# First tile's norm, query and search ahead of the other output units, rows multiplied between the first queries

## What was changed

- TensorE: after output unit 3 come four pieces of the sample state, the first tile's transpose, the last piece, the first tile's query and scores, and three of the four groups of key transposes (the first comes after unit 2). Units 4 to 11 follow. Then the first quarter's v rows are multiplied, tiles 1 and 2 are transposed, head 1's query and scores run, and quarters 1 and 2 are multiplied before and between the halves of head 2's query. The third head's query moves from quarters 0 and 1 to 3 and 4, the fourth's by one quarter.
- VectorE: state additions and key copies move along; the choice of the first step's experts follows unit 3, and the dot products of the quarters 0 and 1 and a weighting stand between the additions of units 6, 8 and 9. The second step's choice stands in one piece after quarter 2.
- ScalarE: the diagonals of the first four quarters are made between the norms, transposes and queries; a square root on an unused column is added ahead.
- The key rows get a buffer of their own, apart from the u ring, so GpSimd no longer waits for the key transposes before the gathers; the waits for two stores move to after the first four u rows. PSUM banks of the transposes change.

```diff
@@ -232,7 +232,7 @@
         KEY_BANK = (4, 0, 1, 2)
         DECAY_BANK, TAIL_BANK, K2_BANK = (0, 1, 7), (1, 2, 6), (6, 7, 0)
         Z_BANK, L2_BANK = (7, 6, 2, 0), (1, 2, 0)
-        XT_BANK = [(2, 4), (0, 1), (2, 3)]
+        XT_BANK = [(7, 3), (2, 3), (6, 7)]
         ACC_BANK = (0, 2, 0)
         TURN_BANK = (6, 6, 0)
         oall = aT
@@ -240,7 +240,7 @@
 
         urow = view(0, G, D)
         vrow = view(G * D, G, D)
-        keys_n = view(0, 2 * HP, P)
+        keys_n = view(26880, 2 * HP, P)
         qT = view(26112, 2, TILES * P)
         scores = view(16384, NSTEP, 2, NK)
         keysT = view(21504, 2 * HP, NK)
@@ -263,13 +263,13 @@
 
         pe_beside, act_beside, dve_beside = {}, {}, {}
         for n_, hd_ in enumerate(HEADS[2:]):
-            a_ = 4 * n_
+            a_ = 4 * n_ + (3, 1, 0)[min(n_, 2)]
             for c_ in range(2):
-                pe_beside[a_ + c_, 0] = [("query", hd_, c_, 0)]
-                pe_beside[a_ + c_, 1] = [("query", hd_, c_, 1)]
-                act_beside.setdefault(a_ + c_ + 2, []).append(("query", hd_, c_))
-            pe_beside[a_ + 3, 1] = [("score", hd_)]
-            act_beside.setdefault(a_ + 5, []).append(("score", hd_))
+                for half_ in range(2):
+                    pe_beside.setdefault((a_ + c_, half_), []).append(("query", hd_, c_, half_))
+                act_beside.setdefault(4 * n_ + c_ + (2 if n_ else 4), []).append(("query", hd_, c_))
+            pe_beside.setdefault((4 * n_ + (3 if n_ else 5), 1), []).append(("score", hd_))
+            act_beside.setdefault(4 * n_ + 5, []).append(("score", hd_))
         for i_ in range(2):
             b_ = PER_TILE * (i_ + 1)
             dve_beside[b_] = [("add", i_)]
@@ -546,6 +546,7 @@
 
                 sp.wait_ge(mix_add, 12)
                 sp.wait_ge(xn_ready, TILES)
+                sp.wait_ge(key_T, 4)
                 sp.dma_start(bias_row, row(b_ple_gate, layer)).then_inc(rows_loaded, 16)
                 sp.dma_start(w_proj[:, :, :], w_ple_proj[bass.ds(layer, 1), :, :].rearrange(
                     "o (k p) n -> p (o k) n", p=P)).then_inc(wproj_loaded, 16)
@@ -700,9 +701,8 @@
                 ).then_inc(stored[5], 16)
 
-                for done in stored:
+                for done in stored[0:4]:
                     pool.wait_ge(done, 16)
-                pool.wait_ge(key_T, 4)
                 u_l = peer_u.rearrange("l e d -> (l e) d")
                 v_l = peer_v.rearrange("l e d -> (l e) d")
 
@@ -716,6 +716,9 @@
                         pool.indirect_dma_start(
                             urow[:, n % G, :], None, u_l,
                             bass.IndirectOffsetOnAxis(ap=at, axis=0)).then_inc(u_loaded[n % G], 16)
+                    if q4 == 0:
+                        for done in stored[4:6]:
+                            pool.wait_ge(done, 16)
                     for n in range(Q4 * q4, Q4 * q4 + Q4):
                         at = idx_u[:, step % 3, n % TOPK:n % TOPK + 1]
                         pool.wait_ge(v_free, n + 1)
@@ -976,6 +979,7 @@
                 out_square(1, 2)
                 out_log(1, 2)
                 out_inverse(1, 2)
+                act.activation(rstd[:, 3:4], eps[:, 0:1], ACT.Sqrt)
 
                 def softmax(step):
 
@@ -1016,77 +1020,8 @@
                         act.wait_ge(score_out, 1)
                     act.activation(x_bank, xn[:, i, :], ACT.Copy).then_inc(x_ready, 1)
-                tile_root(0)
-                tile_T(0)
-                first_scores()
-                gather_operand(0)
-                softmax(0)
-                for i in (1, 2):
-                    tile_root(i)
-                for i in (1, 2):
-                    tile_T(i)
...
-                for q4 in range(NQUAD):
+                def expert(q4):
+
                     step, first = q4 // 4, Q4 * q4
                     unit = ident if step < 2 * HP else twin
                     c = slice(first % TOPK, first % TOPK + Q4)
@@ -1101,6 +1036,87 @@
                         act.activation(diag[:, n % G, :], unit[:, :], ACT.Copy,
                                        scale=wgt[:, step % 3, n % TOPK:n % TOPK + 1]
                                        ).then_inc(diag_ready, 1)
+
+                tile_root(0)
+                tile_T(0)
+                first_scores()
+                gather_operand(0)
+                softmax(0)
+                expert(0)
+                for i in (1, 2):
+                    tile_root(i)
+                expert(1)
+                for i in (1, 2):
+                    tile_T(i)
+                expert(2)
+
...
+                query(HEADS[0], 0)
+                query(HEADS[0], 1)
+                score(HEADS[0])
+                softmax(1)
+                query(HEADS[1], 0)
+                expert(3)
+                query(HEADS[1], 1)
+                score(HEADS[1])
...
+                for q4 in range(4, NQUAD):
+                    step = q4 // 4
+                    expert(q4)
                     if q4 % 4 == 0 and step + 1 < NSTEP:
                         softmax(step + 1)
                     dve.tensor_scalar(aT[:, k, :], ps[:, k % 4, 0:TILES * P], par[:, g0:g0 + 1],
                                       None, ALU.mult).then_inc(aT_half, 1)
 
-            def tile_rstd(i, before, own):
+            def tile_rstd(i, before, own, meanwhile=None):
 
                 dve.wait_ge(sq_done, before)
                 dve.tensor_scalar(ssq[:, i:i + 1], ssq[:, i:i + 1], 1.0 / D, EPS, ALU.mult,
                                   ALU.add).then_inc(var_ready, 1)
+                if meanwhile is not None:
+                    meanwhile()
                 dve.wait_ge(std_ready, before)
                 own.after(dve.reciprocal(rstd[:, i:i + 1], rstd[:, i:i + 1]))
                 own.settle()
@@ -1610,13 +1628,23 @@
 
 
                 dve.wait_ge(ds_decayed, 1)
+                def add_state(j):
+
+                    hd, half = j // 2, j % 2
+                    s_ = dSs[:, 4 * half:4 * half + 4, hd, :]
+                    dve.wait_ge(ds_mm, j + 1)
+                    dve.tensor_tensor(s_, s_, bank(j % 3).rearrange("p (b v) -> p b v", b=4),
+                                      ALU.add).then_inc(ds_add, 1)
+
+                def copy_keys(at):
+
+                    dve.wait_ge(key_T, at + 1)
+                    dve.tensor_copy(keysT[:, 4 * at:4 * at + 4, :].rearrange(
+                        "p a b -> p (a b)"), bank(KEY_BANK[at])).then_inc(key_out, 1)
+
+                for j in range(3):
+                    add_state(j)
                 for n in range(12):
-                    for j in (n,) if n < 5 else (5, 6, 7) if n == 5 else ():
-                        hd, half = j // 2, j % 2
-                        s_ = dSs[:, 4 * half:4 * half + 4, hd, :]
-                        dve.wait_ge(ds_mm, j + 1)
-                        dve.tensor_tensor(s_, s_, bank(j % 3).rearrange("p (b v) -> p b v", b=4),
-                                          ALU.add).then_inc(ds_add, 1)
                     i, m = OUT_UNITS[n]
                     t = h[:, i, WCOLS * m:WCOLS * (m + 1)]
                     dve.wait_ge(mix_mm, n + 1)
@@ -1624,28 +1652,49 @@
                                       ).then_inc(mix_add, 1)
                     if n == LAST_UNIT[i]:
 
-                        tile_rstd(i, i + 1, own)
+                        tile_rstd(i, i + 1, own, (lambda: add_state(3)) if i == 0 else None)
                         if i == 0:
                             dve.wait_ge(rows_loaded, 16)
                         dve.scalar_tensor_tensor(xn[:, i, :], h[:, i, :], rstd[:, i:i + 1],
                                                  gain_row[:, :], ALU.mult, ALU.mult
                                                  ).then_inc(xn_ready, 1)
 
-                    for at in {6: (0,), 8: (1, 2, 3)}.get(n, ()):
-                        dve.wait_ge(key_T, at + 1)
-                        dve.tensor_copy(keysT[:, 4 * at:4 * at + 4, :].rearrange(
-                            "p a b -> p (a b)"), bank(KEY_BANK[at])).then_inc(key_out, 1)
-                    if n == 6:
-
+                    if n == 2:
+                        copy_keys(0)
+                    if n == 3:
+
+                        for j in range(4, 8):
+                            add_state(j)
                         dve.sem_inc(u_free, G)
                         for part in range(4):
                             pick_part(0, part, False, picks)
                             pick_part(0, part, True, picks)
-
-                for part in range(2):
+                    if n == 5:
+                        for at in (1, 2, 3):
+                            copy_keys(at)
+                    if n == 6:
+                        dots(0)
+                    if n == 8:
+                        weigh(0)
+                    if n == 9:
+                        dots(1)
+
+                weigh(1)
+                dots(2)
+                weigh(2)
+                for part in range(4):
```

(108 more changed lines are left out.)

## What the kernel has to compute

```python
h = h + o @ w_out                        # the 12 output units: 3 tiles x 4 column blocks
xb = rmsnorm(h, norm_ffn)
q = xb @ w_pq                            # 8 heads, 2 x 128 columns each
s = einsum('thcd,hcnd->thcn', q, keys)   # 128 keys for each half
sv, si = top_k(s, 16)
cand = sv[:, :, 0, :, None] + sv[:, :, 1, None, :]
cv, ci = top_k(cand, 16)                 # 16 experts for each token and head
gate = softmax(cv)
u = u_tab[idx]                           # rows of 1024 floats, gathered from HBM
hid = gelu(einsum('td,thkd->thk', xb, u))
v = v_tab[idx]
h = h + einsum('thk,thkd->td', gate * hid, v)
```

## Baseline

| | us |
|---|---|
| median of 3 runs | 2510.52 (2509.81 to 2511.47) |
| the profiled execution | 2502.38, its span 2500.8 |
| busy in the span: TensorE | 2142.7 (86%) |
| busy: VectorE | 1447.2 (58%) |
| busy: GpSimd | 1316.3 (53%) |
| busy: ScalarE | 692.5 (28%) |
| chain that ended last | TensorE 46%, DMA 28%, GpSimd 11%, VectorE 7% |

### Profiler output for the unedited kernel

One profiled execution on the slowest core, in us unless ns is written; L12 is line 12 of the kernel. 1 busy time (PEld: TensorE's weight loads), 2 busy tenths in 40 slices (PEclk: granted clock), 3 DMA queues, 4 the chain that ended last, 5 costly groups with the idle time before them and its releaser, 6 DMA issues.

```text
span 2500.8 us, 22276 instructions
## 1 busy us (share of the span) xinstructions
PE 2142.7 (86%) x6952; PEld 1219.3 (49%) x6952; DVE 1447.2 (58%) x3602; ACT 692.5 (28%) x1641; POOL 1316.3 (53%) x1387
## 2 busy tenths in 40 slices
PE   7998989889888877789779998898897798787797
PEld 5667664444334433335456686654443344333354
DVE  1445336566676766676315463365666767666763
ACT  3323223222223331223223232222222223312232
POOL 2013136676777777777100131366677777777771
PEclk9998999999889999989889989999899999888998
DMA  7320079999999999999373201799999999999993
GB/s 226 105 83 24 28 272 341 405 404 406 409 409 409 409 409 409 409 407 406 125 205 101 87 20 51 272 344 404 406 406 409 409 409 405 409 409 409 409 392 134
DMA packets 260983, 761.96 MB, mean 305 GB/s; under 512 B 26973, under 2 KB 91413, under 8 KB 260861
## 3 DMA queue, kind: packets, MB, share of 16 engines
q0 software_dynamic: 188480, 686.97, 70.1%
q1 hardware_dynamic: 72380, 73.50, 9.2%
HBM read 751.66 MB, written 8.72 MB: 304 GB/s over the span
## 4 chain that ended last, share of the span: by engine, by line
PE 46%; DMA 28%; POOL 11%; DVE 7%; issue 5%; ACT 2%; SPq 0%; DVEq 0%; ACTq 0%; POOLq 0%
PE ps L1690 45%; DMA arena<-in_peer_u_dram,idx_u 27%; POOL arena L722 6%; POOL arena L716 5%; DVE arena L1294 3%; DMA wring<-in_w_in_dram 1%; ACT arena L1101 1%; PE ps L1706 0%; DVE xn L1630 0%; DVE wgt L1302 0%; ACT xn L999 0%; DVE arena L1568 0%; DVE arena L1555 0%; DMA h<-in_x_sample_dram 0%; DVE arena L1571 0%
## 5 line engine op out<-in xcount | busy, mean ns | idle before, releaser
L1690 PE MATMUL ps<-arena 128*128 128x512 f32 (+5 forms) x3808 | 1423.4, 529 | 271.5 <-ACT arena L1101 249.5
L1690 PEld LDWEIGHTS ps<-arena 128*128 128x128 f32 (+3 forms) x3808 | 671.6, 204 | 972.5 <-issue 903.2
L1294 DVE CUSTOM_DVE_ANT_0 arena<-arena,ps 128x1024 f32<-128x1024 f32 x640 | 779.7, 1221 | 528.4 <-DMA arena<-in_peer_u_dram,idx_u 508.3
L722 POOL DMA_INDIRECT arena<-in_peer_v_dram,idx_u x640 | 608.0, 950 | 297.0 <-PE ps L1690 160.3
L716 POOL DMA_INDIRECT arena<-in_peer_u_dram,idx_u x640 | 607.8, 950 | 273.5 <-issue 174.5
L1690 PE MATMUL ps<-aT,wring 128*128 128x320 f32 (+2 forms) x1344 | 371.6, 432 | 12.2 <-ACT aT L1008 4.9
L1094 ACT ACTIVATE gelu<-hid 128x4 f32<-128x4 f32 x160 | 32.9, 206 | 1103.3 <-DVE hid L1294 1103.2
L1690 PEld LDWEIGHTS ps<-aT,wring 128*128 128x128 f32 x1344 | 254.5, 197 | 135.6 <-issue 45.4
L1690 PE MATMUL ps<-wring,aT 128*128 128x256 f32 x960 | 224.6, 388 | 3.9 <-ACT aT L1066 2.6
L1690 PEld LDWEIGHTS ps<-wring,aT 128*128 128x128 f32 x960 | 182.0, 193 | 51.9 <-issue 25.7
L1101 ACT ACTIVATE arena<-ident,wgt 128x128 f32<-128x128 f32 x512 | 163.4, 390 | 73.8 <-DVE wgt L1302 72.4
(11 more groups left out here) (297 smaller groups left out, 1355.3 us busy)
## 6 DMA issues: line engine op xcount, KB each, us to landing
wring<-in_w_in_dram SPq DMA_DIRECT2D x28, 1024.0 KB, 5.8
wring<-in_w_peer_q_dram SPq DMA_DIRECT2D x18, 1024.0 KB, 11.8
arena<-in_peer_u_dram,idx_u POOLq DMA_INDIRECT x640, 13.1
arena<-in_peer_v_dram,idx_u POOLq DMA_INDIRECT x640, 13.1
wring<-in_w_out_dram SPq DMA_DIRECT2D x8, 1024.0 KB, 5.3
wring<-in_w_ple_gate_dram SPq DMA_DIRECT2D x8, 1024.0 KB, 17.6
arena<-in_state_gdn_dram POOLq DMA_DIRECT2D x2, 2048.0 KB, 18.5
out_dram<-arena POOLq DMA_DIRECT2D x2, 2048.0 KB, 11.9
```

The costliest lines, as they stand in the source:

```text
L722: pool.indirect_dma_start(vrow[:, n % G, :], None, v_l, bass.IndirectOffsetOnAxis(ap=at, axis=0)).then_inc(v_loaded[n % G], 16)
L1294: dve.tensor_tensor_reduce(out=urow[:, n % G, :], in0=urow[:, n % G, :], in1=x_bank, scale=1.0, scalar=0.0, op0=ALU.mult, op1=ALU.add, acc ...
L1690: return pe.matmul(out, lhsT, rhs, start=start, stop=stop, skip_group_check=True)
```

## A guess before measuring

The prediction took the time to be set by when row gathers reach full rate. A 14 us lead at the second step, partly given back, left 9 us per layer, twice: 2510.5 - 18 = 2492 us, range 2474 to 2508.

## Timing with the edit

The kernel now needs 1.4% less time.

The changed kernel took 2471.83 us (median of 4 runs, 2471.07 to 2479.15) beside 2510.16 us for the kernel before (median of 4 runs, one more than in the table above): ratio 0.986, 95% interval 0.9843 to 0.9878, 35 us faster.

What follows compares the result with a forecast made beforehand.

Steps and rivals of the forecast that it cites:

- the first gather: First layer, GpSimd's first row gather: expected near 323 us, 12 us earlier, 19.2 us after the first tile's transpose at about 304.
- the second step's first row: First layer, first u row gathered for the second step: expected to go out some 14 us before 403.38 us.
- the time of the indices: First layer, the second step's expert indices: expected at 388 us, after head 1's query, scores and picks.
- the rows multiplied between the queries: First layer, TensorE: rows of two quarters expected to be multiplied by the indices' arrival at 388 us; no separate gain given.
- transfer that is missing: First layer, DMA engines from 370 to 390 us: 246 GB/s against 408 when full, so 8 us of transfer missing.
- The moment of full rate: Where the change acts: the time when row gathers run at full rate was said to set the time; 408 GB/s from 410.
- The query of head 1: First layer, TensorE after the output units: queries expected to start at 362 us, some 9 us later than 352.84.
- 26 us were allowed: First layer, from the queries' start at 362 us to indices at 388: a query of 10.46 us, scores and picks.
- The waits that were feared: VectorE waiting for u rows between output-unit additions: 9 us of delay expected, 23 us in the slower case.
- the postponed query of the third head: Later quarters, TensorE: a postponed query of 10.46 us makes later v rows wait a few microseconds, giving back part of the lead.
- 9 us per layer: Net gain expected in each of two layers, 18 us in all.
- The feared way to a slower kernel: Tiles 1 and 2 held back 23 us, second step no earlier, postponed query costing 3 us per layer: 2517; slower 0.11.

## Afterwards

### Why the prediction got the direction right and the size wrong

The measured outcome: 35 us faster by the ratio 0.986 (0.9843 to 0.9878), against a forecast of 18 us and a range whose lower end, 2474 us, lies 2 us above the measured 2471.83 (the ratio, taken of 2510.5, gives 2475).

**Main cause.** In the kernel before, the row rings (8 u rows, 8 v rows) were full some 21 us after the first gather (335.82 to 356.7). No u slot came free until VectorE, which stood 16.89 us for head 1's scores, took its first dot products at 369.64, and no v slot until TensorE had done the queries of two heads and had its diagonals; the ninth v row, the first that needs a freed slot, went out at 383.53 us. With the dot products ahead of the second step's choice, the rows of the first quarters multiplied between the first queries, and the output units left in their old order, that row went out at 368.32 us, the second step's first row at 384.95 us instead of 403.38, and the kernel was 23 us faster (ratio 0.9907, 0.989 to 0.9924). With the first tile's search moved ahead of the other output units alone, it was 11 us faster (0.9956, 0.994 to 0.9972). With both and no dot products among the units it was 38 us faster (0.9848, 0.9832 to 0.9864), as much as the full change or a little more. The use of rows between the first queries is the larger part; some 5 of its 23 us came with the later queries of the third and fourth heads alone (0.998, 0.9967 to 0.9993). The two parts together give about what they give alone: 38 beside 23 + 11 is no clear difference, with intervals of some 4 us on each side. The prediction gave this larger part no term of its own. It named the first gather and the time of the indices, and the rows multiplied between the queries stand in it only as a condition.

**What bounds the seam.** The prediction said that the time is set by when the gathers come to full rate, and counted transfer that is missing. The count held: from 310 to 450 us the changed kernel moved 50.2 MB instead of 43.7, worth 15.7 us at 409 GB/s, and the layer's last u row went out 15.64 us earlier. The moment of full rate did not decide it: the kernel before was at 408 GB/s from 410 us, the changed one at 379 and 397 until 450, and still ahead. The Trainium skill, "Perfetto Trace Analysis", section "Engine Utilization" under "Roofline", puts the bound of a single active core at about 435 GB/s for its 16 DMA engines; the plateau of the traces here is 409, 6% below, and the sums here use the measured plateau.

**The first gather.** It was expected 12 us earlier, near 323 us, and came 16.05 us earlier, at 319.77. The first tile's transpose came at 301.95 and not at 304, and from there to the first gather took 17.8 us instead of 19.2. That second difference is TensorE's clock: the tile's query of 32 matmuls took 5.25 us before, in a stretch with a granted clock of 0.71, after two waits of 1.16 and 1.27 us on TensorE; in the new order it took 3.81 us at a granted clock of 1.00, after waits of 0.24 and 0.21. The 0.71 is a mean over both levels: from 319 to 320 us the granted clock was 0.50, which is 1.2 GHz, and from 322 on 1.00, which is 2.4 GHz. This is in line with the Trainium skill, "TensorE: Matmul & The Clock Gate", section "What's actually happening", which says that a clock gate halves the array's clock from 2.4 to 1.2 GHz when it has been idle. The clocks by stretch, of the kernel before and of the changed one (the query lies in the stretches from 319 and from 304):

```profile
316.00:319.00 3.00, 1.15 (x9) 0.97 (x9) 0.48 (x1) 1.08 (x2) 0.00 (x0) 0.92 1.03 317
319.00:324.00 5.00, 5.00 (x32) 4.98 (x32) 0.00 (x0) 0.00 (x0) 0.00 (x0) 0.71 0.55 177
...
319.00:320.00 1.00, 1.00 (x5) 1.00 (x6) 0.00 (x0) 0.00 (x0) 0.00 (x0) 0.50 0.77 197
```

```profile
301.00:304.00 3.00, 2.76 (x12) 1.15 (x10) 2.69 (x4) 0.92 (x2) 0.00 (x0) 1.00 0.00 0
304.00:309.00 5.00, 4.31 (x36) 4.06 (x36) 0.69 (x1) 0.55 (x2) 1.69 (x1) 1.00 0.31 84
```

But these 16 us are not the gain. With the gathers alone held back by 14.7 us, in the kernel that has both parts without the early dot products, the second step's first row went out at 379.35 instead of 378.90 us (and was used at 390.18 instead of 385.62), and the program lost only 7 to 9 us in two layers.

**The step that failed: the second step's first row, put 14 us earlier, measured 23.08.** The path was right: in the changed kernel this row waited for its indices, the last 2.19 us of them. Its two terms were both too long. The query of head 1 was expected at 362 us because VectorE would wait for u rows among its additions; it started at 357.09. In the changed kernel VectorE waited 3.92 us ahead of the first dot product and 6.42 us ahead of the fifth, and hardly any of it reached TensorE: its waits at the transposes of tiles 1 and 2 and at the query sum to 6.16 us, against 4.84 before. What delayed the query was mainly TensorE's own new work ahead of it, the first quarter's rows with 7.11 us. And from the query's start to the first gather of the second step 26 us were allowed, where 23.21 passed (357.09 to 380.30). Together these are 4.9 and 2.8 us of the 9 that were missing. The last 1.4 lie inside the prediction, between its indices at 388 and the 389.4 that 14 us ahead of 403.38 come to. The waits that were feared could also be taken away wholly: without dot products among the units the query started at 346.42 us, and the second step's first row stood at 378.90, 0.30 us behind the v row ahead of it. The indices were no longer the thing waited for.

**What is given back.** The prediction took 5 us off for the postponed query of the third head; the measured loss is 7.4 (a lead of 23.08 us at the second step, 15.64 at the layer's end). Counted by when the u rows are used, and not by when they go out, it is 7.7 (25.2 at the second step's first row, 17.5 at the layer's last). By the same count the kernels with both parts and no early dot products, with the same and the gathers held back, with the rows used between the queries alone and with the later queries alone lose 5.2, 5.5, 4.3 and 1.9 us, and the kernel with the search moved alone, whose queries stay where they were, 0.9. So the loss goes with the later queries, as the prediction said, and its size was a little small. No run takes the postponement alone out of the full change. Moving the two queries back without using rows earlier made the kernel 5 us faster (0.998, 0.9967 to 0.9993), so the postponement was not a cost by itself.

**The size of the whole.** 9 us per layer were put, and the profiled executions show 15.64 for the first layer and 30.6 over the span; the ratio of the timed runs gives 35. Runs of the kernel before spread from 2501 to 2513 us, and its profiled one (2502.38) was among the shorter ones, which can account for the gap between 30.6 and 35. The feared way to a slower kernel, tiles 1 and 2 held back by 23 us, did not come: they were held back by 4.25.

### What to carry to other kernels

When a producer fills a ring and then stands, an earlier start alone mostly makes it stand longer: starting the gathers 13.6 us earlier gave 3.9 us at the second step, and freeing the first u slots 13 us and the first v slots 15 us earlier gave 18. Once the slots came free early, the same early start was worth 3 to 5 us per layer. Look for the first reuse of a slot, find the engines that free it and what stands in their queues ahead of that, and price a change by the bytes that the bound resource has moved by the time it runs at full rate again. An issue time can flatter: a row that went out 18.4 us earlier was used 12.8 us earlier, behind the rows still on their way, so read a lead where the data is used. Two ways around a wait (rows before the query, or the query before rows) can be worth the same; the simpler one should then be tried first.

### What was not expected of the hardware

The same 32 matmuls of 128x128 took 5.25 us or 3.81 us, according to whether TensorE had stood for 2.4 us shortly before them (granted clock 0.71 against 1.00, part of the time at the 1.2 GHz level). The pair repeats: 5.27 us with the search in its old place in another of the kernels, 3.81 us in two others with it moved. In a chain as short as the first tile's search, moving it to where TensorE comes from work made it 1.4 us shorter without any change in it.
